# Hybrid attention and convolution layer on eight cores: identity from GpSimd, two TensorE waits moved, last norm in three sums

## The diff under test

The identity matrix is no longer cut from the constant table by a DMA: GpSimd writes ones and keeps the diagonal with two selects. TensorE's waits for the conv product (`s_cv`) and for the gated attention (`s_za`) move from ahead of the first gate chunk to ahead of the first `pc` chunk. Ahead of `wo` TensorE waits for 31 of the 32 merged pieces, and for the 32nd only ahead of token tile 4. The sum of squares of each output tile is taken in three parts (chunks 0 to 3, 4 to 6, and 7) instead of two halves. For the last tile VectorE multiplies the first half by the gain `fgb` ahead of time, and that half is then scaled by ScalarE while VectorE scales the second; each half is stored when its own scaling is done.

```diff
--- before.py
+++ after.py
@@ -272,7 +272,7 @@
         cvbm1 = cC[:, 512:768].rearrange("p (q j) -> p q j", q=8)
 
         d_x = [sem("d_x%d" % i) for i in range(4)]
-        d_id = sem("d_id")
+        s_id = sem("s_id")
         d_cA, d_cB, d_cC, d_bv, d_w2, d_pe = (sem("d_" + n) for n in ("cA", "cB", "cC", "bv", "w2", "pe"))
         assert PANEL_EX == 2
         d_pan = [sem("d_pan%d" % i) for i in range(len(pan))]
@@ -288,7 +288,7 @@
         s_sc, s_sa, s_cut, s_pv, s_cch = (sem("s_" + n) for n in ("sc", "sa", "cut", "pv", "cch"))
         s_fs, s_fw = sem("s_fs"), sem("s_fw")
         s_za, s_cv, s_my = sem("s_za"), sem("s_cv"), sem("s_my")
-        s_fsq, s_frs, s_fsc = sem("s_fsq"), sem("s_frs"), sem("s_fsc")
+        s_fsq, s_frs, s_fsc, s_fsa, s_fg = (sem("s_" + n) for n in ("fsq", "frs", "fsc", "fsa", "fg"))
 
 
         order = [8 * a + 2 * c + b for a in range(2) for b in range(2) for c in range(4)]
@@ -481,7 +481,7 @@
                                hc == 0 and g == 0, hc == 1)
                 t.then_inc(s_w2, 1)
 
-            pe.wait_ge(d_id, 16)
+            pe.wait_ge(s_id, 3)
             for tt in range(4):
                 transposes(tt)
             later = {1: (4, 5, 6, 7), 9: (8,), 10: (9,), 11: (10,), 12: (11,), 13: (12,), 14: (13,), 15: (14,), 17: (15,)}
@@ -617,13 +617,17 @@
                 feature_chunk(i, own_cols)
             for i in [i for i in of_seg("u", "cc", "cb", "zc") if i > fills[3][-1]]:
                 feature_chunk(i, halo_cols if chunks[i].seg in ("u", "cc") else own_cols)
-            pe.wait_ge(s_cv, cv_n)
-            pe.wait_ge(s_za, 32)
             for i in of_seg("gm0", "gm1", "pc", "pa"):
+                if i == index["pc", 0, 0]:
+                    pe.wait_ge(s_cv, cv_n)
+                    pe.wait_ge(s_za, 32)
                 mixed = dict(pa=oT, pc=ycT).get(chunks[i].seg)
                 feature_chunk(i, own_cols if mixed is None else lambda c, kc: mixed[:, kc, c.t0:c.t0 + 512])
-            pe.wait_ge(s_my, 32)
+
+            pe.wait_ge(s_my, 31)
             for i in of_seg("wo"):
+                if chunks[i].tile == 4 and chunks[i].ci == 0:
+                    pe.wait_ge(s_my, 32)
                 token_chunk(i, lambda qt, kc: yT[:, kc, qt * 128:(qt + 1) * 128])
 
         def act_program(act):
@@ -788,20 +792,29 @@
                 evac(i, (g0 if c.seg == "gm0" else g1)[:, c.tile % 2, c.ci, :], AF.Sigmoid,
                      bias_col(c.seg, c.tile)).then_inc(s_ea, 1)
             for qt in range(8):
-                for half in range(2):
-                    f = 4 * qt + 2 * half
-                    act.wait_ge(s_ed, ed_at[index["wo", qt, 4 * half + 3]])
+
+                for part, (lo, hi) in enumerate(((0, 4), (4, 7), (7, 8))):
+                    f = 6 * qt + 2 * part
+                    act.wait_ge(s_ed, ed_at[index["wo", qt, hi - 1]])
                     if f:
                         act.wait_ge(s_fsq, f)
-                    act.activation(out=wk[:, 0:1024], in_=resid[:, qt, half * 1024:half * 1024 + 1024], func=AF.Square,
-                                   accum_out=stat[:, 48 + half:49 + half]).then_inc(s_fsq, 1)
+                    act.activation(out=wk[:, 0:256 * (hi - lo)], in_=resid[:, qt, 256 * lo:256 * hi], func=AF.Square,
+                                   accum_out=stat[:, 48 + part:49 + part]).then_inc(s_fsq, 1)
                     act.wait_ge(s_fsq, f + 1)
-                    if half == 0:
-                        act.activation(out=stat[:, 50:51], in_=stat[:, 48:49], func=AF.Identity, scale=1.0 / D,
+                    if part == 0:
+                        act.activation(out=stat[:, 51:52], in_=stat[:, 48:49], func=AF.Identity, scale=1.0 / D,
                                        bias=EPS).then_inc(s_fsq, 1)
+                    elif part == 1:
+                        act.activation(out=stat[:, 52:53], in_=stat[:, 49:50], func=AF.Identity, scale=1.0 / D,
+                                       bias=stat[:, 51:52]).then_inc(s_fsq, 1)
                     else:
-                        act.activation(out=stat[:, 56 + qt:57 + qt], in_=stat[:, 49:50], func=AF.Sqrt, scale=1.0 / D,
-                                       bias=stat[:, 50:51]).then_inc(s_fsq, 1)
+                        act.activation(out=stat[:, 56 + qt:57 + qt], in_=stat[:, 50:51], func=AF.Sqrt, scale=1.0 / D,
+                                       bias=stat[:, 52:53]).then_inc(s_fsq, 1)
+
+            act.wait_ge(s_frs, 8)
+            act.wait_ge(s_fg, 1)
+            act.activation(out=resid[:, 7, 0:1024], in_=resid[:, 7, 0:1024], func=AF.Identity,
+                           scale=stat[:, 47:48]).then_inc(s_fsa, 1)
 
         def dve_program(dve):
             def normed(tt):
@@ -1041,10 +1054,10 @@
                                       op=ALU.add).then_inc(s_my, 1)
 
             def scaled(qt):
-                dve.wait_ge(s_fsq, 4 * qt + 4)
+                dve.wait_ge(s_fsq, 6 * qt + 6)
                 dve.reciprocal(out=stat[:, 40 + qt:41 + qt], in_=stat[:, 56 + qt:57 + qt]).then_inc(s_frs, 1)
                 dve.wait_ge(s_frs, qt + 1)
-                for half in range(2):
+                for half in range(2) if qt < 7 else (1,):
                     sl = resid[:, qt, half * 1024:half * 1024 + 1024]
                     dve.scalar_tensor_tensor(out=sl, in0=sl, scalar=stat[:, 40 + qt:41 + qt],
                                              in1=fgb[:, half * 1024:half * 1024 + 1024], op0=ALU.mult,
@@ -1061,10 +1074,20 @@
                     if c.tile == 1:
                         dve.wait_ge(d_fg, 16)
                     scaled(c.tile - 1)
+                if c.ci == 4 and c.tile == 7:
+                    dve.wait_ge(s_fsq, 6 * 7 + 2)
+                    dve.tensor_tensor(out=resid[:, 7, 0:1024], in0=resid[:, 7, 0:1024], in1=fgb[:, 0:1024],
+                                      op=ALU.mult).then_inc(s_fg, 1)
             scaled(7)
 
         def pool_program(pool):
-            pool.dma_start(out=ident, in_=cBd[:, CB_ID:CB_ID + 128]).then_inc(d_id, 16)
+
+            pool.memset(ident, 1.0).then_inc(s_id, 1)
+            for n, sign in ((1, 1), (2, -1)):
+                pool.wait_ge(s_id, n)
+                pool.affine_select(out=ident, in_=ident, pattern=[[sign, 128]], compare_op=ALU.is_ge, fill=0.0, base=0,
+                                   channel_multiplier=-sign).then_inc(s_id, 1)
+
             def load(k):
                 p = panels[k]
 
@@ -1152,7 +1175,12 @@
             sp.dma_start(out=fgb, in_=fgd).then_inc(d_fg, 16)
             for qt in range(8):
                 for half in range(2):
-                    sp.wait_ge(s_fsc, 2 * qt + half + 1)
+                    if qt < 7:
+                        sp.wait_ge(s_fsc, 2 * qt + half + 1)
+                    elif half == 0:
+                        sp.wait_ge(s_fsa, 1)
+                    else:
+                        sp.wait_ge(s_fsc, 15)
                     sp.dma_start(out=outd[qt * 128:(qt + 1) * 128, half * 1024:half * 1024 + 1024],
                                  in_=resid[:, qt, half * 1024:half * 1024 + 1024]).then_inc(d_out, 16)
             sp.wait_ge(d_out, 256)
```

## The program it belongs to

```python
def hybrid_layer(x, ...):
    hn = rmsnorm(x, norm_g)
    proj = hn @ w_in + b_in
    ...
    y_attn = (o_attn * jax.nn.silu(z_attn)) @ p_attn
    y_conv = (short_conv(u, c_b, c_c, conv_w, conv_b) * jax.nn.silu(z_conv)) @ p_conv
    gm = jax.nn.sigmoid(g_merge).reshape(B, S, N_BRANCHES, D)
    y = gm[:, :, 0] * y_attn + gm[:, :, 1] * y_conv
    return x + y @ w_o

def reference(x, ..., final_g):
    ...
    return rmsnorm(x, final_g)          # x * rsqrt(mean(x * x) + 1e-6) * final_g
```

## Where the time went without the edit

| | before |
|---|---|
| undisturbed timed execution | 1979.87 us |
| profiled execution, own time | 1980.92 us |
| its span on the slowest core | 1979.3 us (all cores 1972.8 to 1979.3) |
| mean granted TensorE clock of that core | 0.989 of full speed |
| TensorE matmul busy | 1908.9 us (96%) |
| VectorE / ScalarE / GpSimd busy | 559.9 / 569.5 / 280.5 us |
| chain that ended last | PE 93%, DVE 3%, issue 2%, ACT 1% |
| DMA | 147.57 MB moved, mean 75 GB/s |

### One profiled run, no edit

One profiled execution on the slowest core, in us unless ns is written; L12 is line 12 of the kernel. 1 busy time (PEld: TensorE's weight loads), 2 busy tenths in 40 slices (PEclk: granted clock), 3 DMA queues, 4 the chain that ended last, 5 costly groups with the idle time before them and its releaser, 6 DMA issues.

```text
span 1979.3 us, 32473 instructions; the slowest of 8 cores (1972.8 to 1979.3 us)
## 1 busy us (share of the span) xinstructions
PE 1908.9 (96%) x12066; PEld 1079.6 (55%) x12066; DVE 559.9 (28%) x1485; ACT 569.5 (29%) x972; POOL 280.5 (14%) x355
## 2 busy tenths in 40 slices
PE   4999999999999999899999999999999999999998
PEld 3444465575575576565445555555444444444687
DVE  5320013324333333534111333332111111111225
ACT  4421215655655655354212000011100001111013
POOL 1001112102112211112111111111111111111200
PEclk9999999999999999899999999999999999999999
DMA  9936625004214211345867777676767677676974
GB/s 230 228 43 68 65 35 52 11 13 44 23 23 44 23 23 23 44 44 54 96 71 79 74 77 77 73 80 72 76 74 84 71 78 76 74 81 87 241 104 150
DMA packets 242105, 147.57 MB, mean 75 GB/s; under 512 B 39456, under 2 KB 236448, under 8 KB 238752
## 3 DMA queue, kind: packets, MB, share of 16 engines
q0 software_dynamic: 235760, 110.17, 52.1%
q1 hardware_dynamic: 6192, 35.31, 5.4%
HBM read 247.24 MB, written 8.39 MB: 129 GB/s over the span
## 4 chain that ended last, share of the span: by engine, by line
PE 93%; DVE 3%; issue 2%; ACT 1%; POOL 0%; DMA 0%; DVEq 0%; SPq 0%; ACTq 0%; POOLq 0%
PE psum L386 92%; PE psum L397 1%; DVE sb_hT L822 1%; DMA sb_R<-xctx 0%; DVE sb_KV L986 0%; DVE sb_oc L905 0%; ACT sb_ex L714 0%; ACT sb_oc L707 0%; POOL sb_ex L1107 0%; DVE sb_R L813 0%; ACT sb_pT L728 0%; DVE sb_KV L983 0%; DVE sb_sm L901 0%; DVE sb_imp L912 0%; POOL sb_pT L1099 0%
## 5 line engine op out<-in xcount | busy, mean ns | idle before, releaser
L386 PE MATMUL psum<-sb_hT,sb_pan 128*128 128x512 bf16 (+2 forms) x4096 | 880.0, 365 | 9.9 <-DVE sb_hT L822 7.6
L386 PEld LDWEIGHTS psum<-sb_hT,sb_pan 128*128 128x128 bf16 x4096 | 399.3, 98 | 413.8 <-issue 19.9
L386 PE MATMUL psum<-sb_hT,sb_KV 128*128 128x512 bf16 (+2 forms) x2048 | 407.8, 360 | 0.0
L386 PE MATMUL psum<-sb_R,sb_KV 128*128 128x512 bf16 (+1 forms) x1328 | 320.4, 350 | 2.7 <-ACT sb_oc L707 1.1
L386 PEld LDWEIGHTS psum<-sb_hT,sb_KV 128*128 128x128 bf16 x2048 | 199.9, 98 | 200.9
L728 ACT ACTIVATE sb_pT<-psum 128x512 bf16<-128x512 f32 x392 | 233.5, 597 | 240.2 <-PE psum L386 239.4
L648 ACT ACTIVATE sb_KV<-psum,sb_cA 128x512 f32<-128x512 f32 (+2 forms) x144 | 92.4, 642 | 689.9 <-PE psum L386 689.8
L386 PE MATMUL psum<-sb_KV,sb_pT 128*128 128x129 bf16 x1728 | 170.8, 222 | 2.4 <-POOL sb_pT L1099 2.1
L386 PEld LDWEIGHTS psum<-sb_R,sb_KV 128*128 128x128 bf16 x1328 | 130.4, 98 | 71.2 <-issue 4.6
L386 PEld LDWEIGHTS psum<-sb_KV,sb_pT 128*128 128x128 bf16 x1728 | 133.1, 99 | 65.6 <-issue 6.0
L1090 POOL DMA_DIRECT2D sb_pan<-w_in x116 | 102.1, 887 | 445.0 <-PE psum L386 410.6
(11 more groups left out here) (108 smaller groups left out, 1078.2 us busy)
## 6 DMA issues: line engine op xcount, KB each, us to landing
sb_pan<-w_in POOLq DMA_DIRECT2D x82, 512.0 KB, 8.7
sb_KV<-w_in POOLq DMA_DIRECT2D x54, 512.0 KB, 10.0
sb_R<-xctx SPq DMA_DIRECT2D x8, 1024.0 KB, 8.3
sb_KV<-xctx SPq DMA_DIRECT2D x8, 1024.0 KB, 13.5
sb_pan<-w_in POOLq DMA_DIRECT2D x32, 256.0 KB, 6.5
sb_pan<-p_conv POOLq DMA_DIRECT2D x16, 512.0 KB, 9.0
sb_KV<-p_attn POOLq DMA_DIRECT2D x16, 512.0 KB, 9.0
sb_hT<-xctx SPq DMA_DIRECT2D x8, 1024.0 KB, 13.3
```

The lines of the kernel that those rows point to most:

```text
L386: return pe.matmul(out, lhsT=lhsT, rhs=rhs, start=start, stop=stop, skip_group_check=True)
```

## A guess before measuring

TensorE was taken as the bound, busy 96% of the span; -4.1 us from two waits, -0.9 us at the last tile and 0 to -0.3 us at the start sum to -5 us of 1980: 1975 us, range 1970 to 1981.

## On the chip

The kernel needs nearly the same time, 0.31% less.

The kernel after takes 1974.27 us against 1980.23 us before (medians): 6.0 us less. The ratio is 0.9969, 95% interval 0.9958 to 0.9981. Executions in which cores of a die show a lower clock and the time is longer are left out of the medians here.

A forecast was written before the change was run, and what follows sets the result against it.

The forecast's parts named there:

- Both waits vanish: TensorE's waits for the last conv product (2.0 us) and last merged tile (2.1 us) both vanish behind independent work.
- They are worth 4.1 us: Removing TensorE's two waits, before the merge and before the output projection, gives back their length: -4.1 us.
- The last tile gives 0.9 us: At the end, the extra VectorE pass nearly eats the shorter Square's gain; second store 1.2 us earlier, sharing queues: -0.9 us.
- The start gives 0 to 0.3 us: First transposes can come 0.6 us sooner, but the second set waits for a normalized tile: 0 to -0.3 us.
- The rival, waits that come back as panel waits: The 2 us gaps were weight-panel slack and return as panel waits; extra VectorE pass delays last tile 2 us: 1982 us.

## Review

### Why the prediction was right on the time and where its sum was off

The main cause of the 6.0 us is that TensorE no longer stands still at two places, ahead of the gates for the last conv product and ahead of the output projection for the last merged piece. With these two waits moved alone the kernel took 1974.60 us against 1980.26, 5.7 of the 6.0 us. The prediction said 5 us less, 1975, and the time came out at 1974.3; two of its terms were mis-sized, in opposite directions, so that it is in part luck that the sum came so near. Its range, 1970 to 1981, also holds the time before, so that the time lies in it says little; that the two waits vanished says more.

**Both waits vanish: right.** The prediction held that eight gate chunks and four token tiles of independent work cover the waits of 2.0 and 2.1 us. The stretch from the last conv product to the last merge fell from 444.2 to 442.0 us, and the one from the last merge to the last addition from 113.1 to 111.0 on the cores that had nothing else there.

**They are worth 4.1 us: too little, the largest error of the sum.** They were worth 5.7. The prediction priced a wait at its length. A core that had stood for these 2 us was often granted only 0.50 of full clock when it went on: 19 of the 24 cores in the three profiles that keep the idle waits (the kernel before, the last norm alone, the identity alone) show it behind one of the two, none of the 24 in the profiles where TensorE has work there. It costs 1.6 to 1.9 us on that core. In the profile before six of the eight cores have it, and the slowest core sets the time, so the kernel pays 1.5 of these 1.6 to 1.9 us. The run that kept both waits but gave TensorE nine throw-away matmuls in each took 1978.76 us (eight of nine executions), 1.5 us less than before, and showed 1.00 on every core there: the idle time, and not the place in the program, brought the clock down. Moving the waits saves 4.2 us more than filling them, close to their length, 2.2 and 2.1 us by the two stretches above; these 4.2 us and 1.5 us of clock make the 5.7.

**The last tile gives 0.9 us: too much.** The prediction held that the extra multiply nearly eats what the smaller last Square saves, and that the second store goes out 1.2 us sooner, close behind the first. The first part was right: the extra multiply of 1.22 us pushed the additions of chunks 5 and 6 and the middle Square back so far that the reciprocal came 2.20 us after the last addition's start, against 2.21 before. In the second part the scaled half is ready 1.2 us sooner, but the two stores are issued one after the other, so the second went out 0.9 us sooner; both halves now move at once, and on most cores the stores end only a little earlier. From the last addition to the end the median went from 8.35 us (32 cores with the old norm) to 8.05 (16 with the new), and with the waits moved it is 8.4 us with either norm. The new norm alone gave 0.4 us, with 0 inside its interval. On the slowest core of the two profiles it was 9.2 and 7.9 us, further apart than the medians. On the eight cores before, the first of the two stores is issued within 0.1 us of the same time after the last addition, and the end differs by 1.3 us, so the cores differ behind that issue; why was not tried.

**The start gives 0 to 0.3 us: right, as far as it can be measured.** With the identity alone changed the kernel took 1979.98 us, 0.3 us less and inside the scatter. The second set of transposes, which the prediction expected to hold TensorE back, starts at a median of 16.5 us on the 16 cores with the new identity and 16.8 on the 32 with the old, and both ranges are over 1 us wide.

**The rival, waits that come back as panel waits: seen, but small.** After the change two of eight cores wait 0.4 and 0.9 us for an output panel, the slowest core among them. With the waits moved alone none did. It takes back less than the clock gives. But on that slowest core the chain that ended last now runs through the load of this panel, 40.8 us or 2% of the span; before, it ran through no panel's load.

### What to carry to other kernels

Price a short idle stretch of the busiest engine by what follows it too: compare, core by core, the matmuls and the granted clock of the few microseconds behind the wait with a core that did not lose its clock. Where a wait can be moved to the first reader of the data, independent work fills it at little cost (here a new wait of up to 0.9 us on two cores); where it can't, a few throw-away matmuls keep the clock up and gave 1.5 of 5.7 us here. Before splitting a chain after the last matmul, see whether the new piece sits ahead of the additions that the chain starts from: here it did, and the shorter Square gained nothing. The split without that piece was not tried.

### What the runs showed that was not expected

A gap of TensorE of only 2.0 to 2.1 us was enough to halve its clock, but not each time: 19 of 48 such gaps did it, at most one on any core, and more often the second gap (16 times) than the first (3 times). What decides which gap does was not tried. The mean clock of a core hides it (0.989 to 0.993 in all profiles); it only shows in stretches of a few microseconds. Stretches below full clock lie elsewhere too: core 1 is granted 0.74 between 40 and 60 us and 0.98 between 800 and 1000 us, in the kernels before and after alike.
